# Sample's latent attention moved between the prompt's expert rows of a two-layer decoder step on one Trainium2 core

## The chip, the cores and the metric

The kernel runs on one core of a Trainium2 chip. The time is that of one execution on the device in microseconds (us). The core's engines work side by side, each in its own order, and wait for each other on semaphores: PE (TensorE: matrix products; transposes are products with the identity), DVE (VectorE), ACT (ScalarE), POOL (GpSimd) and SP (SyncE, which issues loads and stores). POOL issues the gathers of expert rows, since their addresses lie in a table in the core's memory. 16 DMA engines carry all transfers.

## The reference

One inference step of two layers, in 32-bit floats, for 512 Prompt tokens (one sequence) and 64 Sample tokens (8 sequences of 8). Layer 0 mixes tokens by latent attention, layer 1 by a sliding window; after each stands PEER, a mixer of single-neuron experts. Cut to what the change touches (pages of 128 past keys, 4096 past keys for each sequence of Sample; D = 1024, 16 heads, a latent row of 256 and a rotated key of 32 numbers):

```python
def mla_sample(...):
    q_nope, q_pe, ckv, kpe = mla_project(h, ...)
    keys_ckv = concatenate([cache_ckv[page_table], ckv])     # 4096 + 8 rows of 256
    keys_kpe = concatenate([cache_kpe[page_table], kpe])     # 4096 + 8 rows of 32
    q_lat = einsum('bqhn,lhn->bqhl', q_nope, w_uk)
    s = (q_lat @ keys_ckv + q_pe @ keys_kpe) * MLA_SCALE     # masked
    o_lat = softmax(s) @ keys_ckv
    return einsum('bqhl,lhd->bqhd', o_lat, w_uv) @ w_o

def peer(h, w_q, sub_keys, u_tab, v_tab):                    # per token
    s_top, i_top = top_k(q . sub_keys, 16)                   # 8 heads, 2 halves
    best_s, experts = top_k(all 256 sums of a head, 16)      # 8 x 16 = 128 experts
    gates = softmax(best_s)
    act = gelu(h . u_tab[experts])                           # 128 rows of 1024
    return sum((gates * act) * v_tab[experts])               # 128 rows of 1024
```

Each of the four mixers is preceded by a normalisation with shift and scale and followed by a gate; these three are a product of a conditioning vector (9 of them: Prompt's and Sample's 8) with `w_mod`, 1024 x 6144 for each layer. A token of Sample needs Sample's attention output before its own PEER begins; Prompt's tokens do not need it.

## The kernel before

Tokens lie 128 to a partition axis: four tiles of Prompt and a fifth for Sample (its 64 tokens doubled to 128 rows). The program is a row of stages, each of which is a block of its own that begins when all engines have ended the one before.

- `modulation` (four times, of which two are `modulation_from_rows`): shift, scale and gate of one mixer. It loads 12 MB of `w_mod` in six chunks of 2 MB (L229), multiplies (L238), adds bias and gain and spreads the nine rows over the tokens. For layer 1 the rows are made beforehand, in the first expert stage (`ahead`, L1712 and L1904), stored as `mod_rows` and read back.
- `mla`: projection, Prompt's attention, Sample's queries, then `mla_sample`, then `project_out` over five tiles. `mla_sample` goes over 8 sequences of 9 parts: eight parts of four pages (512 keys) and a ninth of the 64 new keys. For a part PE turns the pages (12 transposes, L894 and L895), ACT and DVE copy them out of PSUM (L969, L970, L1011), PE makes scores (L906 to L908), DVE their maximum (L1019), ACT the exponentials (L975), PE turns those (L920), DVE copies (L1043), PE multiplies with the pages (L932), DVE copies the part's result (L1026). POOL joins the nine parts of a sequence (L873 to L876). SP loads the pages four buffers ahead.
- `peer_keys`: queries and keys of five tiles, top 16 of each half. 
- `peer_mix`: the experts. A *slot* is one expert row for each of the 128 tokens of a tile: a gather of 128 x 1024 numbers (512 KB) from the U table (L1724), and one from the V table (L1730). 4 x 128 slots of Prompt and 64 of Sample, 576 in all, in *groups* of 8 in rings of 8 buffers for U and 8 for V. On DVE a dot (L1756) of each U row with the token; after 128 of them one gelu on ACT (L1872), the coefficients on DVE (L1806) and a diagonal matrix for each slot on ACT (L1880); on PE two matmuls (L1921, L1922; each appears as two records in the trace) add the diagonal times the V row to two banks of PSUM. So V rows come 18 groups behind U rows (`BEHIND = SLOTS + LAG`): the stage begins with U rows alone and ends with V rows alone. Between groups DVE ranks one head of the next tile at a time (L1492 to L1500), and then numbers its experts (`key_numbers`, L1769 to L1777).

The order on every engine is that of the text; nothing but buffers and semaphores moves it. POOL's order is given by these lines (each row waits for its buffer, `px_u_free` or `px_v_free`):

```python
            for it in range(ALL + BEHIND):
                if it < ALL:
...
                    u_rows(it)
                if it >= BEHIND:
...
                    v_rows(it - BEHIND)
```

## Time and profile before

| | |
|---|---|
| median of 3 runs | 5503.19 us (5495.0 to 5516.94) |
| the profiled execution | 5492.06 us |
| its span in the trace | 5490.2 us |
| mean granted TensorE clock | 0.839 of 2.4 GHz |
| busy: PE, DVE, POOL, ACT | 4062.5, 2654.7, 2535.1, 878.3 us |
| read from HBM | 1357 MB, 248 GB/s over the span |

Stages, from the span's start: setup to 23 us, modulation to 92, latent projection and Prompt's attention to 468, Sample's queries to 484, `mla_sample` to 996, `project_out` to 1088, modulation to 1160, layer 0's keys to 1361, layer 0's experts to 3047, modulation from rows to 3083, window attention to 3590, modulation from rows to 3615, layer 1's keys to 3815, layer 1's experts to 5470, final norm to the end. A share of busy time is to be read stage by stage, since each stage has another limit. A busy PE may run at half clock: the granted clock stands beside it.

### The profile page before, as it was taken

Reading aid. Unit: us, or ns where it says so; the run is one execution under the profiler, and the core shown is the slowest. Engines: PE = TensorE matmul, PEld = TensorE weight load, DVE = VectorE, ACT = ScalarE, POOL = GpSimd, SP = SyncE. Lnnn points to the kernel's source line nnn. Section 1 sums busy time; section 2 is a strip of 40 time slices with the busy share of each in tenths; the row PEclk is TensorE's granted clock in tenths of the full one; section 3 lists DMA queues with packets and bytes.
Section 4 is the critical chain, followed back from the end, with each engine's and each line's share of the span. In section 5 each row is a group of like instructions: output and inputs, shape, how many; then the busy total and the mean of one; then the engine's idle time right before and its main releaser. Section 6 shows DMA issues by size and latency. Waiting matters only on the chain. (4 is left out here: it accounts for less than half of the span.)

```text
span 5490.2 us, 49877 instructions
## 1 busy us (share of the span) xinstructions
PE 4062.5 (74%) x11193; PEld 1926.9 (35%) x11193; DVE 2654.7 (48%) x6349; ACT 878.3 (16%) x2261; POOL 2535.1 (46%) x2472
## 2 busy tenths in 40 slices
PE   6777999787617787777899588766017787787898
PEld 2444555334102333333343245334003333333342
DVE  1153333138786556566410236248886565565400
ACT  1122222011001111111121012011001111111121
POOL 0000211000677777777755000000877777777754
PEclk8898999888758888988899775778558888888899
DMA  4001332121999999999998300121899999999986
GB/s 167 6 0 38 81 81 79 62 93 61 382 332 394 390 410 385 408 410 387 409 333 298 134 4 5 47 76 51 305 349 401 395 410 393 409 387 404 404 305 244
DMA packets 488610, 1362.70 MB, mean 248 GB/s; under 512 B 83699, under 2 KB 157501, under 8 KB 488452
## 3 DMA queue, kind: packets, MB, share of 16 engines
q0 software_dynamic: 331776, 1208.11, 57.3%
q1 hardware_dynamic: 156510, 153.30, 8.8%
q14 instruction: 86, 0.70, 0.0%
q8 instruction: 22, 0.36, 0.0%
q10 hardware_dynamic: 216, 0.22, 0.0%
HBM read 1357.02 MB, written 5.87 MB: 248 GB/s over the span
## 5 line engine op out<-in xcount | busy, mean ns | idle before, releaser
L1921 PE MATMUL bank<-px_v,px_d 128*128 128x512 f32 (+1 forms) x2304 | 1331.8, 663 | 881.7 <-DMA px_v<-in_peer_v,px_experts 881.6
L1756 DVE SCALAR_TENSOR_TENSOR px_u<-px_u,h 128x1024 f32<-128x1024 f32 x1152 | 1401.3, 1226 | 972.1 <-DMA px_u<-in_peer_u,px_experts 928.1
L1724 POOL DMA_INDIRECT px_u<-in_peer_u,px_experts x1152 | 1266.8, 1100 | 405.0 <-issue 346.1
L1730 POOL DMA_INDIRECT px_v<-in_peer_v,px_experts x1152 | 1135.1, 985 | 495.1 <-PE bank L1922 248.6
L1922 PE MATMUL bank<-px_v,px_d 128*128 128x512 f32 (+1 forms) x2304 | 1273.4, 636 | 0.0
L1921 PEld LDWEIGHTS bank<-px_v,px_d 128*128 128x128 f32 (+1 forms) x2304 | 460.2, 205 | 1540.7 <-issue 1540.7
L1880 ACT ACTIVATE px_d<-ident,px_coef 128x128 f32<-128x128 f32 x1024 | 408.5, 402 | 2114.5 <-PE bank L1922 2093.3
L1922 PEld LDWEIGHTS bank<-px_v,px_d 128*128 128x128 f32 (+1 forms) x2304 | 467.0, 203 | 652.2 <-issue 652.2
L1621 PE MATMUL bank<-pk_hT,pk_w 128*128 128x512 f32 x512 | 230.0, 603 | 0.0
L1718 POOL MEMSET px_zero<- 128x512 f32 x2 | 1.1, 525 | 394.3 <-POOLq L1528 394.3
L1904 PE MATMUL bank<-px_v,cT 128*9 128x512 f32 x192 | 109.8, 739 | 81.8 <-DMA px_v<-in_w_mod 81.8
L863 POOL COPY sa_qb<-qlT 128x128 f32 (+1 forms) x8 | 2.3, 292 | 334.1 <-PE bank L912 334.0
L1543 POOL TENSOR_TENSOR pk_rms_inv<-pk_squares,stat 128x5 f32<-128x5 f32 x2 | 0.4, 200 | 318.0 <-ACT junk L1554 318.0
L1813 DVE TENSOR_TENSOR px_y<-bank,mod 128x512 f32<-128x512 f32 (+1 forms) x20 | 12.8, 683 | 277.8 <-PE bank L1924 277.8
L1621 PEld LDWEIGHTS bank<-pk_hT,pk_w 128*128 128x128 f32 x512 | 96.9, 194 | 110.2 <-issue 110.2
L1019 DVE TENSOR_REDUCE sa_ntop<-bank 128x1 f32<-128x512 f32 (+1 forms) x72 | 46.1, 640 | 177.0 <-PE bank L908 176.7
L1806 DVE TENSOR_TENSOR px_coef<-px_gelus,px_e 128x128 f32<-128x128 f32 (+1 forms) x12 | 3.2, 268 | 247.6 <-ACT px_gelus L1872 247.1
L932 PE MATMUL bank<-sa_kv,sa_probsT 128*128 128x256 f32 x512 | 120.7, 379 | 0.0
L1256 POOL COPY wt_qs<-qkv 128x1024 f32 x4 | 4.2, 1042 | 239.5 <-POOLq L1299 141.5
L894 PE MATMUL bank<-ident,sa_kv 128*128 128x128 f32 x512 | 92.1, 282 | 29.3 <-DMA sa_kv<-in_cache_mla_kpe 28.9
L1236 PE MATMUL bank<-sp_w,sp_hT 128*128 128x512 f32 x240 | 105.7, 601 | 5.9 <-DVE qkv L1203 5.1
L238 PE MATMUL bank<-m_w,cT 128*9 128x512 f32 x192 | 88.3, 618 | 28.1 <-DMA m_w<-in_w_mod 28.1
(322 smaller groups left out, 4224.5 us busy)
## 6 DMA issues: line engine op xcount, KB each, us to landing
sa_kv<-in_cache_mla_ckv SPq DMA_DIRECT2D x256, 128.0 KB, 2.0
m_w<-in_w_mod SPq DMA_DIRECT2D x12, 2048.0 KB, 8.3
px_v<-in_w_mod SPq DMA_DIRECT2D x12, 2048.0 KB, 19.8
px_u<-in_peer_u,px_experts POOLq DMA_INDIRECT x1152, 6.6
px_v<-in_peer_v,px_experts POOLq DMA_INDIRECT x1152, 6.5
pk_w<-in_peer_w_q SPq DMA_DIRECT2D x32, 512.0 KB, 3.6
sp_w<-in_swa_w_qkv SPq DMA_DIRECT2D x1, 6144.0 KB, 18.4
sa_kv<-in_cache_mla_kpe SPq DMA_DIRECT2D x256, 16.0 KB, 1.7
```

The source lines that it names most:

```text
L238: last = pe.matmul(bank[n % 2][0:DB + 1, :], cT[:, c, :], w[n % 2][:, c, :], start=(c == 0), stop=(c == DC - 1))
L894: pe.transpose(bank[c][:, j * P:(j + 1) * P], kv[slot][:, j, c * P:(c + 1) * P], ident[:])
L932: last = pe.matmul(out[:, 0:KL], probsT[g % 2][:, j * P:(j + 1) * P], kv[g % KR][:, j, 0:KL], start=(j == 0), stop=(j == GP - 1))
L1236: last = pe.matmul(bank[2 + n][:], hT[:, c, :], w[:, c, n * 512:(n + 1) * 512], start=(c == 0), stop=(c == DC - 1))
L1621: pe.matmul(wide[:], w[p][:, c, :], hT[:, c, 0:SEQ], start=(c == 0), stop=(c == DC - 1))
L1724: pool.indirect_dma_start(ur[r][:], None, u_tab, offset(ap=experts[:, it * RING + r:it * RING + r + 1], axis=0)).then_inc(u_in[r], 16)
L1730: pool.indirect_dma_start(vr[r][:], None, v_tab, offset(ap=experts[:, it * RING + r:it * RING + r + 1], axis=0)).then_inc(v_in[r], 16)
L1756: nc.vector.scalar_tensor_tensor(out=ur[r][:], in0=ur[r][:], scalar=1.0, in1=h2[:, t, :], op0=ALU.mult, op1=ALU.mult, accum_out=dots[:, t, ...
L1880: nc.scalar.activation(diag[r][:, 0:shape.shape[1]], shape[:], ACT.Copy, scale=coef[:, bass.ds(j * ND + r, 1)]).then_inc(S_d, 1)
L1904: last = pe.matmul(bank[4 + odd][0:DB + 1, :], cT[:, c, :], w[odd][:, c, :], start=(c == 0), stop=(c == DC - 1))
L1921: pe.matmul(lo[0:rows, :], diag[r][:, 0:rows], vr[v][:, 0:512], start=False, stop=False)
L1922: pe.matmul(hi[0:rows, :], diag[r][:, 0:rows], vr[v][:, 512:D], start=False, stop=False).then_inc(S_vf, 1)
```

## The change

- `mla_sample` is no stage any more. Sample's queries and keys are kept aside, and `peer_rows`, which takes the place of `peer_mix` in both layers, carries the latent work in layer 0 as single steps between the slots of Prompt: 16 steps in 21 slots, four steps for a part (turn; scores and maximum; exponentials and the product of the part before; turn the exponentials and copy the product). All copies of pages go to ACT, the join to DVE.
- In slots 384 to 511 Sample's output projection, its normalisation and its PEER keys follow, as single steps, one key half in three slots; its 64 slots of experts come last, as before. `project_out` and layer 0's `peer_keys` do Prompt's four tiles alone.
- `peer_rows` has rings of 6 for U and 6 for V, and makes gelu and coefficients for each group of 8. V rows are issued one group behind U rows; a slot's diagonal is made 10 slots and its mix 12 slots behind its dot. In layer 0, up to slot 384, the row of slot 3 of each 8 is not mixed by PE but summed by DVE (`weigh`), 14 slots behind its dot.
- All `w_mod` products are made once, at the start (`modulation_rows`): 24 chunks of 2 MB in six rounds of four, each of the four in a strip of 32 columns of PE's array; the rows go to `mod_rows` in HBM. `load_modulation` (four times) reads them, spread over the tokens.

The diff, cut to its core:

```diff
-def modulation(nc, a, sbuf, sem, bank, cT, sel, mod, layer, sub):
+def modulation_rows(nc, a, sbuf, sem, bank, cT, mod_rows):
...
+            for r in range(ROUNDS):
+                for j in range(STRIPS):
+                    pe.wait_ge(w_in[r % 2][j], 16 * (r // 2 + 1))
...
+                for c in range(DC):
+                    for j in range(STRIPS):
+                        last = pe.matmul(bank[STRIPS * (r % 2) + j][strip(j), :], cT[:, c, :], w[r % 2][j][:, c, :],
+                                         start=(c == 0), stop=(c == DC - 1))
...
-def mla_sample(nc, a, sbuf, sem, bank, ident, ckv, ckvT, kpeT, qlT, qpT, wuv, o_tok):
...
-def peer_mix(nc, a, sbuf, sem, bank, x, ident, mod, layer, h2, best, key, ranks, ahead):
+def peer_rows(nc, a, sbuf, sem, bank, x, ident, mod, junk, stat, layer, h2, best, key, ranks, mod_rows, landed, latent=None):
...
+    RG = 8
+    RU, RV, RD = RING, RING, 8
...
+    DIAG_AT, SUM_AT, MIX_AT = 10, 14, 12
+    ST = NTP * HK - HK
...
+    summed = lambda slot: latent is not None and slot < ST and slot % RG == 3
...
+        def latent_steps(now):
+            return range(-(-16 * now // 21), min(-(-16 * (now + 1) // 21), 4 * (PARTS + 1)))
...
+            for g in range(GROUPS + 1):
+                if g < GROUPS:
...
+                    for slot in range(g * RG, (g + 1) * RG):
+                        if slot >= RU:
+                            pool.wait_ge(S_uf, slot - RU + 1)
+                        rows(u_tab, ur[slot % RU], slot, u_in[slot % RU])
+                if g >= 1:
+                    for slot in range((g - 1) * RG, g * RG):
...
+                                pool.wait_ge(S_vf, mixed_to[gone + 1])
+                        rows(v_tab, vr[slot % RV], slot, v_in[slot % RV])
...
+            for now in range(ALL + MIX_AT + 1):
+                if now < ALL:
+                    dot(now)
...
+                if now % RG == 1 and RG <= now <= ALL + RG:
+                    coefs(now // RG - 1)
+                if now >= SUM_AT and summed(now - SUM_AT):
+                    weigh(now - SUM_AT)
...
+                    if 16 <= at < 16 + 8 * PH and at % 8 == 0:
+                        rank(t + 1, at // 8 - 2)
```

Order on POOL, layer 0's expert stage once both rings are full, before: `px0_u0` to `px0_u7` are the buffers of U rows, `px0_v` those of V rows, and the wait is for a buffer to be free.

```order
L1730 DMA px0_v<-in_peer_v,px0_experts 128x1024 [waits px0_v_free] x8
L1724 DMA px0_u0<-in_peer_u,px0_experts 128x1024 [waits px0_u_free]
L1724 DMA px0_u1<-in_peer_u,px0_experts 128x1024 [waits px0_u_free]
L1724 DMA px0_u2<-in_peer_u,px0_experts 128x1024 [waits px0_u_free]
L1724 DMA px0_u3<-in_peer_u,px0_experts 128x1024 [waits px0_u_free]
L1724 DMA px0_u4<-in_peer_u,px0_experts 128x1024 [waits px0_u_free]
L1724 DMA px0_u5<-in_peer_u,px0_experts 128x1024 [waits px0_u_free]
L1724 DMA px0_u6<-in_peer_u,px0_experts 128x1024 [waits px0_u_free]
L1724 DMA px0_u7<-in_peer_u,px0_experts 128x1024 [waits px0_u_free]
L1730 DMA px0_v<-in_peer_v,px0_experts 128x1024 [waits px0_v_free] x8
```

And now, the third group of U rows and the V rows of the group before:

```order
L1556 DMA px0_u4<-in_peer_u,px0_experts 128x1024 [waits px0_u_free]
L1556 DMA px0_u5<-in_peer_u,px0_experts 128x1024 [waits px0_u_free]
L1556 DMA px0_u0<-in_peer_u,px0_experts 128x1024 [waits px0_u_free]
L1556 DMA px0_u1<-in_peer_u,px0_experts 128x1024 [waits px0_u_free]
L1556 DMA px0_u2<-in_peer_u,px0_experts 128x1024 [waits px0_u_free]
L1556 DMA px0_u3<-in_peer_u,px0_experts 128x1024 [waits px0_u_free]
L1556 DMA px0_u4<-in_peer_u,px0_experts 128x1024 [waits px0_u_free]
L1556 DMA px0_u5<-in_peer_u,px0_experts 128x1024 [waits px0_u_free]
L1556 DMA px0_v2<-in_peer_v,px0_experts 128x1024 [waits px0_v_free]
L1556 DMA px0_v3<-in_peer_v,px0_experts 128x1024 [waits px0_v_summed]
L1556 DMA px0_v4<-in_peer_v,px0_experts 128x1024 [waits px0_v_free]
L1556 DMA px0_v5<-in_peer_v,px0_experts 128x1024 [waits px0_v_free]
```

The blocks of eight have stayed, while the buffers repeat after six: the last two rows of a block wait for buffers that the first two of the same block filled, and one V row in eight waits for DVE's sum (`px0_v_summed`).

Order on DVE around the ranking of one head (`cand` to `all_places`), layer 0, before: it comes after the eighth dot of a group.

```order
L1756 SCALAR_TENSOR_TENSOR px_u,px_dots<-px_u,h_0 128x1024
L1756 ISA [waits px0_u_in7]
L1756 SCALAR_TENSOR_TENSOR px_u,px_dots<-px_u,h_0 128x1024
L1492 ISA x2
L1492 TENSOR_TENSOR cand<-best 128x256
L93 ISA
L1494 MAX head_best<-cand 128x8 [waits px0_rank_step,px0_iota_in]
L93 REGISTER_ALU
L1495 MAX_INDEX head_place<-head_best,cand 128x8 [waits px0_rank_step,px0_iota_in]
L93 REGISTER_ALU
L1496 MATCH_REPLACE rest<-head_best,cand 128x256 [waits px0_rank_step,px0_iota_in]
L93 REGISTER_ALU
```

And now, with the latent steps (`px_ntop`, `px_room`) near it, over 12 rows:

```order
L1590 SCALAR_TENSOR_TENSOR px_u,px_dots<-px_u,h_0 128x1024 [waits u_in4]
L1253 TENSOR_TENSOR cand<-best 128x256
L1255 MAX head_best<-cand 128x8 [waits px0_rank_step]
L1256 MAX_INDEX head_place<-head_best,cand 128x8 [waits px0_rank_step]
L1257 MATCH_REPLACE rest<-head_best,cand 128x256 [waits px0_rank_step]
L1258 MAX head_best<-rest 128x8 [waits px0_rank_step]
L1259 MAX_INDEX head_place<-head_best,rest 128x8 [waits px0_rank_step]
L1260 COPY all_best<-head_best 128x16 [waits px0_rank_step]
L1261 COPY all_places<-head_place 128x16
L1590 SCALAR_TENSOR_TENSOR px_u,px_dots<-px_u,h_0 128x1024 [waits u_in5,px0_rank_step]
L1615 TENSOR_TENSOR px_coef<-px_gelus,px_e 128x8 [waits px0_v_summed,px0_diag_ready,px0_gelu]
L1604 SCALAR_TENSOR_TENSOR px_acc<-px_v,px_coef,px_acc 128x1024 [waits px0_v_summed,px0_coef,v_in3]
```

The ranking stands behind the first dot of a group (buffer 4) and ahead of the second (buffer 5), then come the coefficients of the group before and the summed V row.

Order on PE, layer 0's expert stage, before: nothing but mixes, two matmuls for each slot, each slot behind its V row and its diagonal matrix.

```order
L1921 MATMUL bank0<-px0_v,px0_d0 128x512 [waits px0_v_in0,px0_diag_ready,px0_zeroed]
L1922 MATMUL bank1<-px0_v,px0_d0 128x512
L1917 REGISTER_ALU
L1921 MATMUL bank0<-px0_v,px0_d1 128x512 [waits px0_v_in1,px0_diag_ready,px0_zeroed]
L1922 MATMUL bank1<-px0_v,px0_d1 128x512
L1917 REGISTER_ALU
L1921 MATMUL bank0<-px0_v,px0_d2 128x512 [waits px0_v_in2,px0_diag_ready,px0_zeroed]
L1922 MATMUL bank1<-px0_v,px0_d2 128x512
```

And now (`px_room` holds pages, their turned copies and the exponentials; `qlT` and `qpT` are Sample's queries):

```order
L1911 MATMUL bank<-px_v,px_d 128x512 [waits v_in2,px0_diag_ready]
L1912 MATMUL bank<-px_v,px_d 128x512
L1932 MATMUL bank<-px_room,qlT 128x512 [waits px0_kT_ready]
L1933 MATMUL bank<-px_room,qlT 128x512
L1934 MATMUL bank<-px_room,qpT 128x512
L1911 MATMUL bank<-px_v,px_d 128x512 [waits v_in3,px0_diag_ready]
L1912 MATMUL bank<-px_v,px_d 128x512
L1911 MATMUL bank<-px_v,px_d 128x512 [waits v_in4,px0_diag_ready]
L1912 MATMUL bank<-px_v,px_d 128x512
L1945 MATMUL bank<-ckvS,px_room 128x256 [waits px0_part_done,px0_probsT_ready]
L1951 MATMUL bank<-ident,px_room 128x128 [waits px0_probs_ready]
L1951 MATMUL bank<-ident,px_room 128x128 x3
```

Between mixes stand the scores of a part (L1932 to L1934), the product of the part before (L1945) and the turned exponentials (L1951), each behind a wait for ACT.

## Rows read from the trace of the kernel before

**Rows 1.** the page's part 2: DMA busy share in 40 slices, tenths

```profile
DMA  4001332121999999999998300121899999999986
```

**Rows 2.** windows: length, busy us (instructions) by engine, clock, DMA share, GB/s

```profile
23.00:92.00 69.00, 62.25 (x120) 15.21 (x120) 9.44 (x13) 3.52 (x6) 0.00 (x0) 0.89 0.42 151
484.00:996.00 512.00, 444.27 (x2072) 284.30 (x2072) 178.51 (x409) 122.20 (x298) 78.92 (x65) 0.96 0.28 75
996.00:1088.00 92.00, 76.74 (x200) 35.72 (x200) 13.05 (x15) 5.14 (x11) 0.00 (x0) 0.92 0.21 71
1088.00:1160.00 72.00, 62.17 (x120) 15.50 (x120) 9.43 (x13) 5.97 (x11) 0.00 (x0) 0.83 0.43 149
1160.00:1361.00 201.00, 171.88 (x728) 106.80 (x728) 143.35 (x768) 34.57 (x96) 1.37 (x2) 0.89 0.16 47
2800.00:2900.00 100.00, 100.00 (x235) 44.27 (x234) 0.00 (x0) 23.57 (x59) 54.91 (x59) 1.00 0.86 305
3047.00:3083.00 36.00, 0.00 (x0) 0.00 (x0) 9.36 (x8) 4.92 (x9) 0.00 (x0) 0.50 0.63 182
3226.00:3420.00 194.00, 163.81 (x544) 111.94 (x544) 125.13 (x512) 61.31 (x216) 5.55 (x8) 0.54 0.00 1
3590.00:3615.00 25.00, 0.00 (x0) 0.00 (x0) 9.36 (x8) 3.95 (x7) 0.00 (x0) 0.50 0.54 156
3815.00:4000.00 185.00, 3.78 (x4) 1.18 (x4) 157.65 (x289) 0.31 (x1) 137.44 (x98) 0.51 0.78 266
4600.00:5000.00 400.00, 309.48 (x613) 130.65 (x612) 230.85 (x415) 63.92 (x155) 307.08 (x306) 0.86 1.01 398
```

**Rows 3.** lines, 4600:5000: xcount | busy us, mean ns | idle before

```profile
L1756 DVE SCALAR_TENSOR_TENSOR px_u<-px_u,h 128x1024 f32<-128x1024 f32 x152 | 186.3, 1226 | 158.2 <-DMA px_u<-in_peer_u,px_experts 152.9
L1724 POOL DMA_INDIRECT px_u<-in_peer_u,px_experts x154 | 156.9, 1019 | 46.9 <-issue 46.9
L1730 POOL DMA_INDIRECT px_v<-in_peer_v,px_experts x152 | 151.2, 995 | 46.3 <-issue 43.6 <-PE bank L1922 2.7
```

**Rows 4.** waits, 4600 to 5000 us: us in total, times, longest

```profile
DVE px_u L1756 <- DMA px_u<-in_peer_u,px_experts: 152.9, 27, 10.5
PE bank L1921 <- DMA px_v<-in_peer_v,px_experts: 90.5, 19, 7.6
```

**Rows 5.** timeline, layer 1's first row: start and length in us

```profile
3833.62 1.04 POOL L1724 DMA_INDIRECT px_u<-in_peer_u,px_experts  x1 [16.46 <-DVE px_experts L1789]
3837.94 1.23 DVE L1756 SCALAR_TENSOR_TENSOR px_u<-px_u,h 128x1024 f32<-128x1024 f32 x1 [4.60 <-DMA px_u<-in_peer_u,px_experts]
```

**Rows 6.** timeline of VectorE, one head's ranking: its first and last instruction

```profile
4405.01 0.42 DVE L1492 TENSOR_TENSOR cand<-best 128x256 f32 x1
...
4408.60 0.17 DVE L1500 COPY all_places<-head_place 128x16 uint32 x1
```

**Rows 7.** timeline of GpSimd and VectorE, a group of rows beside key numbers

```profile
4572.26 2.29 DVE L1775 TENSOR_TENSOR px_hot<-px_ijf,px_iota 128x2048 f32<-128x2048 f32 x1
4572.42 2.94 POOL L1724 DMA_INDIRECT px_u<-in_peer_u,px_experts  x1 [0.30 <-issue]
4575.67 2.03 POOL L1724 DMA_INDIRECT px_u<-in_peer_u,px_experts  x1 [0.30 <-issue]
...
4598.51 0.94 POOL L1724 DMA_INDIRECT px_u<-in_peer_u,px_experts  x1 [0.30 <-issue]
```

**Rows 8.** timeline of TensorE, mixes after a pause

```profile
2213.48 2.05 PE L1921 MATMUL bank<-px_v,px_d 128*128 128x512 f32 x2 [5.59 <-DMA px_v<-in_peer_v,px_experts]
...
2216.66 1.02 PE L1921 MATMUL bank<-px_v,px_d 128*128 128x512 f32 x2
```

**Rows 9.** the page's part 6: DMA issues, KB each, median us to landing

```profile
sa_kv<-in_cache_mla_ckv SPq DMA_DIRECT2D x256, 128.0 KB, 2.0
m_w<-in_w_mod SPq DMA_DIRECT2D x12, 2048.0 KB, 8.3
px_u<-in_peer_u,px_experts POOLq DMA_INDIRECT x1152, 6.6
```

## What was predicted before the changed kernel ran

> **What bounds the kernel now.** I began with the page's row of DMA shares by slice [rows 1]: two long stretches of nines (the two expert stages, 1361 to 3047 us and 3815 to 5470 us) and a low stretch between. The table of windows [rows 2] then gives each stage its limit. From 484 to 996 us, Sample's latent attention, TensorE is busy 444.27 of 512 us at a granted clock of 0.96 of 2.4 GHz while the DMA engines are at 0.28. From 4600 to 5000 us, the steady part of an expert stage, the DMA engines are at 1.01 and 398 GB/s, TensorE at 309 of 400 us. So one stage has idle DMA and the other has idle TensorE, and the change lays the first over the second.
>
> The steady part does 613 mix records; a slot (one U row and one V row for 128 tokens) has four, so 613 / 4 = 153 slots in 400 us: 2.61 us a slot, **20.9 us per group of 8**. At its end, where only V rows are left (2800 to 2900 us), it is 235 records in 100 us with TensorE always busy: **1.70 us a slot** at the full clock. At its head only U rows come (3815 to 4000 us) at 266 GB/s. The lines and waits of the steady part [rows 3, 4] say the same: VectorE waits 152.9 us and TensorE 90.5 us for rows, and each of the 306 issues on GpSimd is 1.00 to 1.02 us plus 0.30 between issues: 16 of them are 20.9 us too. DMA and GpSimd are both full there, so nothing that is added to either is hidden.
>
> **The change part by part**, against the profiled execution's span of 5490.2 us; its own time is 1.9 us more, the median of the runs 11.1 us above that, so 13 us are added at the end.
>
> *Latent stage out of its place*: minus 512 us [rows 2]. *Its projection and keys*: the output projection and layer 0's keys do four tiles instead of five. Of 92 us a fifth less a fixed part: minus 15. Of 201 us: minus 35. The fifth tile's work goes into the expert stage (below).
>
> *Modulation*: four stages of 69, 72, 36 and 25 us [rows 2], 202 us, become one stage that loads all 24 chunks of 2 MB and four short loads of finished rows. The first of the old stages moves 151 GB/s at a share of 0.42, hence 360 GB/s at a full share: 50.3 MB / 360 = 140 us, with about 23 us of first landing (8.3 us a chunk [rows 9]), additions and stores 163. If the four column strips of the array do not work at once, TensorE decides: at most 62.25 / 6 = 10.4 us a chunk, 249 us. I take 163, since the old 10.4 also holds matmuls that spread rows over partitions and that go. The four loads: 3.1 MB is 9 us at the full rate and 20 at the 156 GB/s of 3590 to 3615; I take 13.5, together 54. So 217 against 202: plus 15 (minus 20 to plus 130). Renewing semaphores more often: plus 8, an estimate below the 25 to 36 us of the stages that hold it now.
>
> Base: 5490 - 512 - 15 - 35 + 15 + 8 = **4951 us**, if the two expert stages kept their 1686 and 1655 us. They will not.
>
> *The rings.* Six rows each for U and V instead of eight, 8 U then 8 V issues on GpSimd. Now the seventh and eighth V row of a group wait for mixes of V rows issued just before them, and the seventh and eighth U row for dots of U rows issued just before. That is a chain in each group: V0 issued, landed, mixed, V6, V7, next U0, landed, dot, dot, U7, V0. A landing is 4.3 us alone (issue at 3833.62, dot at 3837.94 [rows 5]) and 6.6 in the median [rows 9]; a mix after a pause 3.2 us (2213.48 to 2216.66 [rows 8]), a running one 1.70, middle 2.5; an issue 1.25; a dot 1.23 [rows 3], about 1.29 with its read-out (an estimate). Plain group: 2 x 6.5 + 2.5 + 3 x 1.25 + 2 x 1.29 = **21.8 us**, just above the DMA bound of 20.9. In half the groups of a tile VectorE ranks one head for the next tile, and does it between those two dots: 4405.01 to 4408.77, 3.76 us [rows 6]. With a landing of 5.5, as the queue is then emptier, 2 x 5.5 + 2.5 + 3.75 + 2.58 + 3.76 = 23.6; I take **24.0** (bounds 21.2 and 26.3). Two groups per tile hold the key numbers: before, such a group takes 4598.51 - 4572.42 = **26.1 us**, with U issues stretched to 2.94 and 2.03 us beside the long VectorE operations [rows 7]. Mean of a tile: (8 x 24.0 + 2 x 26.1 + 6 x 21.8) / 16 = 23.4.
>
> *Layer 1* has no latent work: 27 fill + 64 x 23.4 + 8 x 21.8 + 20 tail = 1719 against 1655: **plus 64**. The old long tail of V rows alone is gone (good), the denser cycle is slower per slot (bad).
>
> *Layer 0, latent phase.* 21 slots carry 16 latent steps, so 1.52 parts per group over 47.25 groups. Bounds for a group: DMA 20.9 plus four pages a part (0.90 MB a group, 2.3 us at 398 GB/s): 23.2. TensorE 7 x 1.70 + 1.52 x 444.27 / 72 = 21.3 at the full clock (one row in eight is summed by VectorE: 1.23 us there, not in the chain). VectorE 8 x 1.29 + 1.2 + 1.52 x 2.5 (178.51 / 72), rank: below 19. GpSimd 20.9 as before; its joins go to VectorE. The 256 pairs of page loads stand on SP's queue, past nothing that the expert rows need, and each lands in 2.0 us [rows 9] four buffers ahead: nothing. What is new is order: a mix stands behind a latent step on TensorE (6.17 / 4 = 1.5 us), and a dot behind a maximum that itself waits for that step's scores (about 1 us); behind it on VectorE wait the next dots, and on GpSimd the U rows they free. So the chain grows by 2.5: 24.3 plain, 26.5 with rank, 28.6 with key numbers; mean 25.9, with eight joins of about 5 us half covered **26.5** (bounds 23.2 and 30). The scalar engine's extra work has its slack there.
>
> Then 16.75 groups with Sample's own projection and keys, 24.0; 8 groups of Sample's rows, 22. Stage: 27 + 47.25 x 26.5 + 16.75 x 24.0 + 8 x 22 + 20 = 1877 against 1686: **plus 191**. Sum: 4951 + 191 + 64 = 5206, and 13: **5220 us**.
>
> **Rivals.** *The chain is covered (A).* If landings stay near 5 us the DMA engines decide in every group: 27 + 47.25 x 23.2 + 24.75 x 20.9 + 20 = 1660, and 47 + 72 x 20.9 = 1552. 4951 - 26 - 103 + 13 = **4835 us**. For it: the steady part before is at 1.01 with the same issue order. Against it: it has eight buffers, and key groups at 26.1 already. Half-way cases reach 5050.
>
> *GpSimd's issues are stretched (B), the slower side.* In the U-only head, dots run beside issues without a pause and 98 issues take 137.44 us, 1.40 each [rows 2]; with 0.30 that is 1.71, 16 of them 27.3 us. VectorE is now denser in every group. At 27.5 in layer 1 and 29.5 in the latent phase: 1686 becomes 27 + 1394 + 16.75 x 28 + 8 x 27.4 + 20 = 2129, 1655 becomes 2026, sum 4951 + 443 + 371 + 13 = **5780 us**. It makes the kernel slower than before from 2.0 us per group above my values on (284 us over 144 groups). Against it: in the steady part, with dots at 186 of 400 us, issues are 1.00 to 1.02 [rows 3]. The Trainium skill, "SBUF — State Buffer", section "Who interferes with whom", has VectorE and GpSimd share one port pair by an exclusive lock, whole instructions long, taken by a VectorE instruction with two SBUF inputs against GpSimd reads; rows 7 agree (2.94 beside a 2.29 us operation), rows 3 do not for dots, which have two inputs as well. By that rule every issue would wait for a dot, and the time would be B's.
>
> *TensorE at 1.2 GHz (C).* The prompt stage of 3226 to 3420 us is busy 163.81 of 194 us and is granted 0.54 [rows 2]. At that clock TensorE's 21.3 us a latent group become 42.6, so 47.25 x 16.1 = 760 us more: **5980 us**. Against it: the latent stage itself had 0.96 and the steady part 0.86.
>
> *The strips do not overlap (D)*: 249 instead of 163, **5305 us**, inside the range.
>
> **How the numbers follow.** Forecast (5060 to 5440, with D) 0.60; A and half-way 0.24, mostly 4900 to 5050; B from half its size on 0.11; C 0.03; rest 0.02. Range **4900 to 5480**. A measurement here tells 0.5% (27 us) from no change. Faster by more: 0.60 less 0.02, 0.24: 0.82; within: 0.05; slower: 0.13. The likeliest time is 5220.
>
> **What would show it.** The latent stage absent, and the first expert stage near 1880 us; 26 us between first U issues of successive groups in it, 23 to 24 in layer 1, where DMA share is about 0.87 instead of 1.01; GpSimd's V issues waiting for mixes and U issues for dots, right after a rank; modulation 160 us once. Wrong if the DMA share in layer 1 is 1.0 (then A), if issues average over 1.25 us (B), or if the granted clock in the latent phase is below 0.8 (C).

## The result and the profile after

The changed kernel takes 5578.87 us in the median (5569.92 to 5595.43, 4 runs) against 5502.67: a ratio of 1.0139, with a 95% interval of 1.0107 to 1.0171. It is slower by 76 us. The prediction said 5220 us, 4900 to 5480, and faster. The profiled execution has a span of 5579.4 us at a mean clock of 0.819.

The page's part 2 of the changed kernel, slices of 139 us (tenths busy; last row GB/s):

```profile
PEclk7799897989989989888879558967887787787788
DMA  9300118999989889999970011168898898898897
GB/s 350 116 6 0 59 55 298 316 319 327 324 296 328 315 306 326 362 339 323 341 286 13 0 50 42 51 245 308 323 325 308 321 334 306 320 325 311 309 338 284
```

The gap of the old row [rows 1] is smaller by the latent stage, and both expert stages are at 8 and 9 instead of 9: mostly 300 to 340 GB/s instead of mostly 380 to 410. The windows of the changed kernel in the latent phase and in layer 1's expert stage (same columns as [rows 2]):

```profile
1300.00:2300.00 1000.00, 798.06 (x2399) 396.86 (x2399) 547.86 (x1061) 293.21 (x632) 641.55 (x552) 0.90 0.91 321
4300.00:4900.00 600.00, 370.31 (x735) 156.53 (x734) 280.14 (x520) 66.33 (x211) 413.89 (x368) 0.80 0.89 321
```

Against 4600 to 5000 us of before, layer 1 has a DMA share of 0.89 for 1.01, 321 GB/s for 398, and 735 mix records in 600 us, four to a slot: 3.27 us a slot for 2.61. The groups of that stage, and what its engines waited for in the same 600 us (engine, line, waited for: us in total, times, longest):

```profile
L1911 PE MATMUL bank<-px_v,px_d 128*128 128x512 f32 x367 | 220.9, 687 | 223.1 <-DMA px_v<-in_peer_v,px_experts 201.4 <-ACT px_d L1814 21.6
L1590 DVE SCALAR_TENSOR_TENSOR px_u<-px_u,h 128x1024 f32<-128x1024 f32 x183 | 219.4, 1224 | 319.8 <-DMA px_u<-in_peer_u,px_experts 317.7
L1556 POOL DMA_INDIRECT px_v<-in_peer_v,px_experts x184 | 211.1, 1147 | 94.0 <-PE bank L1912 49.5 <-issue 44.5
L1556 POOL DMA_INDIRECT px_u<-in_peer_u,px_experts x184 | 204.0, 1109 | 92.4 <-issue 50.9 <-DVE px_u L1590 41.5
```

```profile
DVE px_u L1590 <- DMA px_u<-in_peer_u,px_experts: 317.7, 44, 15.1
PE bank L1911 <- DMA px_v<-in_peer_v,px_experts: 201.4, 20, 14.9
POOL px_v L1556 <- PE bank L1912: 49.5, 38, 2.7
POOL px_u L1556 <- DVE px_u L1590: 41.5, 17, 5.4
```

VectorE's wait for U rows is 317.7 us in 600 for 152.9 in 400 [rows 4], TensorE's for V rows 201.4 for 90.5. New are GpSimd's own waits: 49.5 us for mixes and 41.5 us for dots. GpSimd waits for the engines that wait for its rows.

From its first to its last instruction in the trace, layer 0's expert stage now lasts 2055 us (1685 before) and layer 1's 1922 (1655 before), where 1877 and 1719 were expected. All other stages together went from 2151 to 1602 us, 549 less, where the prediction had 512 + 15 + 35 - 15 - 8 = 539. What was missed lies in the two expert stages.

### The profile page after: what moved, and what is told of

It reads as the page before. It is cut to its first block and busy times, and to the rows that moved or that the text cites. A ratio compares the mean times of both kernels' runs of the same rounds, so it can differ in the third digit from the quotient of the medians.

```text
span 5579.4 us, 41330 instructions
## 1 busy us (share of the span) xinstructions
PE 3852.7 (69%) x10889; PEld 1857.9 (33%) x10889; DVE 2626.9 (47%) x6470; ACT 960.7 (17%) x2555; POOL 2679.7 (48%) x2407
## 5 line engine op out<-in xcount | busy, mean ns | idle before, releaser
L1556 POOL DMA_INDIRECT px_v<-in_peer_v,px_experts x1152 | 1331.3, 1156 | 686.8 <-PE bank L1912 424.1
L1911 PEld LDWEIGHTS bank<-px_v,px_d 128*128 128x128 f32 (+1 forms) x2208 | 430.2, 209 | 1740.5 <-issue 1088.5
L1912 PEld LDWEIGHTS bank<-px_v,px_d 128*128 128x128 f32 (+1 forms) x2208 | 455.6, 206 | 649.1 <-issue 649.1
L1814 ACT ACTIVATE px_d<-ident,px_coef 128x128 f32<-128x128 f32 x976 | 329.2, 391 | 1440.5 <-DVE px_coef L1615 1422.3
L1693 DVE TENSOR_REDUCE px_ntop<-bank 128x1 f32<-128x512 f32 (+1 forms) x72 | 45.9, 638 | 365.0 <-PE bank L1934 364.5
L1943 PE MATMUL bank<-px_room 128*128 128x256 f32 x512 | 123.4, 384 | 0.0
L271 PE MATMUL bank<-mr_w,cT 128*9 128x512 f32 x384 | 55.3, 740 | 95.5 <-DMA mr_w<-in_w_mod 95.5
L1943 PEld LDWEIGHTS bank<-px_room 128*128 128x128 f32 x512 | 98.7, 194 | 45.9 <-issue 35.5
L1923 PE MATMUL bank<-ident,px_room 128*128 128x128 f32 x512 | 95.3, 288 | 24.3 <-DMA px_room<-in_cache_mla_kpe 24.3
L1932 PE MATMUL bank<-px_room,qlT 128*128 128x512 f32 x128 | 77.3, 688 | 41.6 <-ACT px_room L1828 41.6
L1590 DVE DVE_READ_ACCUMULATOR px_u<-px_u,h 128x1 f32 x1152 | 94.0, 82 | 0.0
```

The source lines that it names most:

```text
L271: last = pe.matmul(bank[STRIPS * (r % 2) + j][strip(j), :], cT[:, c, :], w[r % 2][j][:, c, :], start=(c == 0), stop=(c == DC - 1))
L1556: pool.indirect_dma_start(ring[:], None, table, offset(ap=experts[:, slot:slot + 1], axis=0)).then_inc(landed, 16)
L1590: nc.vector.scalar_tensor_tensor(out=u[:], in0=u[:], scalar=1.0, in1=h2[:, tile_of(slot), :], op0=ALU.mult, op1=ALU.mult, accum_out=dots[: ...
L1693: kd.step(nc.vector.tensor_reduce(ntop[:, b % 2, g:g + 1], src, AX_X, ALU.max, negate=True))
L1814: nc.scalar.activation(diag[n % RD][:, 0:shape.shape[1]], shape[:], ACT.Copy, scale=coef[:, slot % KEEP:slot % KEEP + 1]).then_inc(S_d, 1)
L1911: pe.matmul(bank[0][0:m, :], d[:, 0:m], v[:, 0:512], start=first, stop=last)
```

## The experiments

Two theories stood against each other at first. **R**: eight rows issued in a block on a ring of six wait for themselves, so a group lasts as long as the loop of issue, landing, use and free buffer. **S**: GpSimd's issues are longer beside VectorE's dense work (1.13 and 1.16 us in the mean for 1.10 and 0.99), and that is the pace. After the first run came **R2**, the same kind of loop through VectorE's sum, against **L**, the latent steps as such.

Each edit is to the changed kernel unless it says otherwise. A *group* is the time from one group's first U issue to the next one's, read from the trace; "latent" is the mean of groups 1 to 46 of layer 0, "layer 1" of its groups 1 to 62. The changed kernel has 29.0 and 26.5 us.

**e1_turns: U and V in turn.** On GpSimd:

```diff
+    LV = 8
...
-                    for slot in range(g * RG, (g + 1) * RG):
...
-                        rows(u_tab, ur[slot % RU], slot, u_in[slot % RU])
-                if g >= 1:
-                    for slot in range((g - 1) * RG, g * RG):
...
-                        rows(v_tab, vr[slot % RV], slot, v_in[slot % RV])
...
+            for slot in range(ALL + LV):
+                if slot < ALL:
...
+                    rows(u_tab, ur[slot % RU], slot, u_in[slot % RU])
+                if slot >= LV:
+                    v_row(slot - LV)
```

> GpSimd issues U and V rows in turn (U of slot s, then V of slot s - 8) instead of eight and eight; rings of six, the latent steps, ranking and all sums stay. Theory R (a block of eight on a ring of six waits for itself: landing, mix, dot in a chain of 24.8 us in a plain group of layer 1): the chain goes, a group falls to the 16 issues, 20.5 to 22 us in layer 1 and 23 to 25 us in the latent phase; the kernel takes 4900 to 5080 us. Theory S (issues on GpSimd are stretched by VectorE, from 1.00 to 1.14 us, and this sets the pace): the order makes no difference to the number or length of issues, groups stay at 25 to 27 us, the kernel at 5500 to 5600 us.

5452.14 us, ratio 0.991 (0.9893 to 0.9926): faster than before, but less than theory R had it. Layer 1's groups fell from 26.5 to 22.8 us as R says; the latent ones rose to 32.7. GpSimd's waits in 1300 to 2300 us, and one of them in the timeline, with the U issue just before it (start and length in us):

```profile
POOL px_v L1557 <- DVE px_acc L1606: 300.7, 28, 17.2
```

```profile
1505.26 1.46 POOL L1557 DMA_INDIRECT px_u<-in_peer_u,px_experts  x1 [0.30 <-issue]
1517.96 0.94 POOL L1557 DMA_INDIRECT px_v<-in_peer_v,px_experts  x1 [11.24 <-DVE px_acc L1606]
1515.18 1.23 DVE L1592 SCALAR_TENSOR_TENSOR px_u<-px_u,h 128x1024 f32<-128x1024 f32 x1
...
1516.41 1.28 DVE L1606 SCALAR_TENSOR_TENSOR px_acc<-px_v,px_coef,px_acc 128x1024 f32<-128x1024 f32 x1
```

A V issue stands 11.24 us until VectorE has summed the row six slots before; that sum (1516.41) stands 14 slots behind its dot, so behind the dot (1515.18) of the very U row that GpSimd issued just before this V row (1505.26), and here behind a ranking as well. The summed row is no wait in blocks; in turns it closed a loop of its own.

**e2_ring8: rings of eight in layer 1.**

```diff
-    RU, RV, RD = RING, RING, 8
+    RU = RV = RD = 8 if layer else RING
+    RD = 8
...
```

> Rings of eight for U and V in layer 1 alone (there is room without the latent buffers), with the order of eight and eight kept; layer 0 as it is. Theory R: layer 1's groups fall from 24.8 (plain) and 27.2 us (with ranking) to 21 to 22.5 us, its stage by 64 x 4 to 5 us, 250 to 330 us, the kernel to 5250 to 5330 us. Theory S: issues are still stretched, less than 60 us. If neither, and the pauses of TensorE at half clock are the cost: plain groups fall by about 2 us, 120 us.

5323.33 us, within R's range. Layer 1's groups fell to 22.8 us (plain 21.6, with ranking 23.2), the latent ones stayed at 29.2. Its window in layer 1, and the line of GpSimd's V issues there:

```profile
3900.00:5000.00 1100.00, 779.50 (x1551) 329.57 (x1550) 598.82 (x1142) 136.45 (x441) 864.85 (x772) 0.84 0.98 368
L1558 POOL DMA_INDIRECT px_v<-in_peer_v,px_experts x387 | 470.2, 1215 | 118.0 <-issue 109.5 <-PE bank L1914 8.5
```

The DMA share is 0.98, and 772 issues keep GpSimd busy 864.85 of 1100 us, which with 0.30 between issues is all of the time. V issues are longer than in the changed kernel (1.215 for 1.147 us) and the groups are 3.7 us shorter: the length of the issues does not set the pace of the changed kernel (theory S falls for that), it is the next bound, together with the DMA engines.

**e3_rank3: the ranking behind the fourth dot.**

```diff
-                    if 16 <= at < 16 + 8 * PH and at % 8 == 0:
+                    if 16 <= at < 16 + 8 * PH and at % 8 == 3:
```

> The ranking of a head stands behind the fourth dot of a group instead of the first, so that the eighth U row of the group no longer waits for it; all else stays. Theory R: the groups with ranking (56 of 144) lose 2.0 to 2.4 us of their 27.2 and 29.5, the kernel 110 to 135 us: about 5450 us. Theory S: ranking costs by stretching issues wherever it stands: 5560 to 5590 us.

5421.76 us, 157 us less, somewhat more than R's 110 to 135. In layer 1 the groups with ranking fell from 27.2 to 24.5 us, to the plain ones' 24.7. They come from the block of U rows, where the wait before the eighth U issue fell from 2.8 to 0.3 us and that issue itself from 1.76 to 1.03 us in the mean (below); 0.5 of the two came back elsewhere.

**e4_nolatent: no latent attention for Sample** (its output projection is left out too).

```diff
-        peer(nc, a, sbuf, sem, bank, x, ident, mod, mod_rows, stat, rstd, junk, 0, landed, latent)
...
+            peer(nc, a, sbuf, sem, bank, x, ident, mod, mod_rows, stat, rstd, junk, 0, landed, None)
```

> Leaves out Sample's latent attention and its output projection; Sample's keys are again made in layer 0's key stage (35 us more there), and all V rows are mixed by TensorE. If the latent steps cost 2.5 us a group as the prediction had it: layer 0's groups fall from 28.8 to 26.3 us as in layer 1, its expert stage by 120 to 150 us, the kernel to 5460 to 5500 us. If the rings set the pace of layer 0 alone and the latent steps are hidden: 5570 to 5610 us. If the latent steps are the bound of layer 0: its groups fall below 24 us, the kernel under 5300 us.

5492.69 us. Layer 0's groups fell from 29.0 to 26.6 us, the same as layer 1's 26.5 in that run. So the latent steps and VectorE's sums, which this edit takes away as well, cost 2.4 us a group, about 114 us in 47 groups, where the prediction took 2.5 for the steps. Against e6_nosum, which has the steps without the sums (28.5), the steps alone are 1.9 us. Laying the latent stage into the expert stage works; the expert stage it is laid into is the slow part.

**e5_turns10: in turns, V ten slots behind U, the sum 12 behind its dot.** On top of e1_turns:

```diff
-    DIAG_AT, SUM_AT, MIX_AT = 10, 14, 12
-    LV = 8
+    DIAG_AT, SUM_AT, MIX_AT = 10, 12, 12
+    LV = 10
```

> U and V rows in turn as before this run (e1_turns), but V ten slots behind U instead of eight, and VectorE's sum 12 slots behind its dot instead of 14. In e1_turns the groups of the latent phase rose from 28.8 to 32 us, and GpSimd waited 300.7 us in 1000 for the summed row (28 times, 10.7 us each), while layer 1's groups fell from 26.3 to 22.6. Theory R2 (the same kind of loop: a V row waits for the sum of the row six slots before, which stands behind a dot whose U row was issued too late): the wait goes, the latent phase falls to 24 to 26 us a group, the kernel to 5070 to 5180 us. Theory L (the latent steps, in order between dots and mixes, hold the phase at 28 or more whatever the rows do): 5300 us or more.

4986.61 us (4974.12 to 4996.51), ratio 0.9065 (0.905 to 0.908): 520 us less than before and below R2's range. Latent groups 24.3 us, layer 1's 22.1. Its windows in the latent phase and in layer 1, and GpSimd's waits for mixes and for sums in the latent phase (700 us):

```profile
1300.00:2000.00 700.00, 630.22 (x1976) 315.31 (x1975) 458.63 (x878) 251.54 (x532) 529.56 (x456) 0.97 1.01 374
3800.00:4200.00 400.00, 285.35 (x579) 100.87 (x578) 228.03 (x436) 50.67 (x165) 311.87 (x290) 0.98 0.99 380
POOL px_v L1557 <- PE bank L1914: 24.3, 33, 7.1
POOL px_v L1557 <- DVE px_acc L1606: 11.5, 5, 4.6
```

In the latent phase the DMA engines are at 1.01 and TensorE is busy 630.22 of 700 us at 0.97: both idle resources of before are used at once. The wait for the sum is 11.5 us for 200.4 in the same stretch of e1_turns. Theory L falls.

**e6_nosum: blocks of eight, no sums on VectorE.**

```diff
-    summed = lambda slot: latent is not None and slot < ST and slot % RG == 3
+    summed = lambda slot: latent is not None and slot < ST and slot % RG == 8
```

> The changed kernel with blocks of eight, but TensorE mixes all rows and VectorE sums none (that part of the change undone). Theory R: in blocks the summed row is no wait (it doesn't show among GpSimd's); one more mix of 1.7 us a group stands before the row that frees the seventh and eighth buffer only where it comes first in the block, so 0 to 1 us a group more, the kernel 5580 to 5630 us. If the sum's 1.2 us on VectorE were in the chain: 5520 to 5560 us.

5558.99 us: 20 us less, where R expected the same or more. Latent groups 28.5 for 29.0. This is one execution, and the difference, 0.36%, is less than the executions of the changed kernel differ by (5569.92 to 5595.43): the sum may cost a little in blocks, a gain from it doesn't show.

**e7_turns_nosum: e1_turns with that edit of e6_nosum.**

> e1_turns without VectorE's sums: TensorE mixes all rows; V eight slots behind U. Theory R2: the 10.7 us wait of each group goes with the sum, and what stays is the wait for a mix: 24 to 26.5 us a group in the latent phase, the kernel 5090 to 5220 us. Theory L: 28 us or more, 5300 us or more.

5093.46 us; latent groups 25.4 for e1_turns' 32.7. The wait for the sum was the 7 us. GpSimd still waited 70.3 us in 700 for mixes.

**e8_warm: TensorE kept busy between groups, layer 1.**

```diff
                         mix(now - MIX_AT)
+                    if latent is None and (now - MIX_AT) % RG == RG - 1:
+                        for _ in range(8):
+                            pe.matmul(bank[4][:], ident[:], h2[:, 0, 0:512], start=True, stop=True)
```

> The changed kernel, in layer 1 with eight more matmuls (128x512 each, of no use, into a bank that is free there) behind the last mix of each group, so that TensorE does not pause for 8.6 us before the next group's first mix. Theory R, where the term for the mix after a pause was too small: the first mixes take 1.7 instead of 3.4 to 3.7 us, the seventh V row goes out 1.7 to 2 us earlier, a plain group of layer 1 falls from 24.8 to 23 us, the kernel to 5440 to 5470 us. If landings alone set it: no change, 5570 to 5590 us.

5540.86 us, 38 us less. TensorE's timeline over the same groups as below:

```profile
4483.48 7.03 PE L2013 MATMUL bank<-h,ident 128*128 128x512 f32 x16
4492.24 1.10 PE L1911 MATMUL bank<-px_v,px_d 128*128 128x512 f32 x2 [1.73 <-DMA px_v<-in_peer_v,px_experts]
...
4494.04 1.02 PE L1911 MATMUL bank<-px_v,px_d 128*128 128x512 f32 x2
```

The first mix is now at full clock (granted 1.00 from 4492.24 to 4494.04, which is 1.80 us; in the changed kernel 0.53 from 4505.63 to 4508.99, 3.36 us). Plain groups fell from 24.8 to 23.2 us, as R says, but those with ranking stayed at 27.3: in these the seventh V row waits for GpSimd's own stretched issues first, so that the mix is not late. So the kernel gained about a third of what was expected: 1.65 us in some 30 plain groups are 50 us.

**e9_turns10_nosum: e5_turns10 without sums.**

> e5_turns10 (turns, V ten slots behind U) without VectorE's sums: TensorE mixes every row. It parts the two edits of e5_turns10 and shows what the sums are worth where the rows set the pace. If the sums are worth the mix they save TensorE in the latent phase (1.7 us a group, TensorE at 90% there): 47 x 1 to 1.7 us, 5030 to 5070 us. If only V's distance counts: 4970 to 5000 us.

4971.32 us; latent groups 24.2. V's distance (eight to ten slots, 5093.46 to 4971.32) was worth 122 us; VectorE's sums are worth nothing here either.

**e10_turns10_ring8: e5_turns10 with rings of eight in layer 1.**

> e5_turns10 with rings of eight in layer 1. Theory R: with rows in turn the rings of six hold nothing up any more, layer 1 is at GpSimd's 16 issues and at the DMA engines' rate (22 us a group, DMA share 0.99), so nothing changes: 4965 to 5000 us. If rings still held: 0.5 to 1.5 us a group, 4880 to 4950 us.

5011.15 us, 11 us above R's range; layer 1's groups 22.4 for 22.1. With rows in turn two more buffers do not help: the ring was a bound only together with the blocks.

**e11_gaps: a memset behind each dot, layer 1.**

```diff
                                                accum_out=dots[:, slot % KEEP:slot % KEEP + 1]).then_inc(S_uf, 1)
+                if latent is None:
+                    nc.vector.memset(gap[:, slot:slot + 1], 0.0)
```

> The changed kernel, in layer 1 with one memset of one column (no input, of no use) behind each dot on VectorE, so that dots no longer start 1.15 us apart without a pause. In groups with ranking three issues of GpSimd (U7, V0, V1) take 1.8 to 2.0 us where such dots run, against 0.94 elsewhere. Theory S (the dots without a pause hold the issues up): these issues fall to 1.0 to 1.3 us and the 32 groups with ranking lose 1.5 to 2.5 us, the kernel 45 to 80 us: 5500 to 5535 us. If it is the dots as such, pause or not: 5575 to 5600 us.

5553.13 us. It did not do what it was made for. VectorE's and GpSimd's timelines in a group with ranking:

```profile
4272.78 1.22 DVE L1591 SCALAR_TENSOR_TENSOR px_u<-px_u,h 128x1024 f32<-128x1024 f32 x1
4272.80 0.06 DVE L1594 MEMSET px_gap<- 128x1 f32 x1
...
4273.93 1.28 DVE L1591 SCALAR_TENSOR_TENSOR px_u<-px_u,h 128x1024 f32<-128x1024 f32 x1
...
4275.15 1.21 DVE L1591 SCALAR_TENSOR_TENSOR px_u<-px_u,h 128x1024 f32<-128x1024 f32 x1
4273.96 0.93 POOL L1557 DMA_INDIRECT px_v<-in_peer_v,px_experts  x1 [0.30 <-issue]
4275.20 1.98 POOL L1557 DMA_INDIRECT px_v<-in_peer_v,px_experts  x1 [0.31 <-issue]
```

The memset runs 0.02 us after the next dot has begun, beside it; dots still start 1.15 to 1.22 us apart, and one V issue of two is still 1.98 us. Its time is in neither theory's range. What did change is that more issues got ahead of a dot, like the one at 4273.96: it began 0.03 us after the dot's start, took 0.93 us, and the dot took 1.28 for 1.22. In layer 1 of this run 86 issues did so, in the changed kernel 16. What makes an issue long is settled further below, from the traces.

**e12_turns12: in turns, V 12 slots behind, diagonal 12, mix and sum 14.**

> Rows in turn, V twelve slots behind U, a slot's diagonal 12, its mix and VectorE's sum 14 slots behind its dot (e5_turns10: 10, 10, 12, 12). What counts for a V row is that the mix or sum of the row six before is done when its issue comes up: the sum stands 14 slots behind, V's issue 12 + 6 behind, four slots between, as in e5_turns10 (12 and 10 + 6). Theory R2: same pace, 4960 to 5010 us. If a greater distance as such gave more cover to the latent steps: under 4950 us.

5030.26 us, 44 us above e5_turns10 and 20 us past R2's range; latent groups 24.6, layer 1's 22.5. A greater distance brings nothing. It is one execution; the 0.3 to 0.4 us a group are not explained.

## Why the prediction was wrong

The base held, and so did the sizes of the latent and the ranking steps. What failed is one step: **the chain of a plain group, put at 21.8 us.** It measured 24.8 us. Here is such a group of layer 1 in the changed kernel, GpSimd's issues of U0 and U7, V0 and V5 to V7, the next U0 and V0, then the mix and the dot between them:

```profile
4488.21 0.94 POOL L1556 DMA_INDIRECT px_u<-in_peer_u,px_experts  x1 [0.30 <-issue]
...
4497.63 1.05 POOL L1556 DMA_INDIRECT px_u<-in_peer_u,px_experts  x1 [0.30 <-issue]
4498.99 1.16 POOL L1556 DMA_INDIRECT px_v<-in_peer_v,px_experts  x1 [0.30 <-issue]
...
4505.95 0.94 POOL L1556 DMA_INDIRECT px_v<-in_peer_v,px_experts  x1 [0.30 <-issue]
4509.43 0.94 POOL L1556 DMA_INDIRECT px_v<-in_peer_v,px_experts  x1 [2.54 <-PE bank L1912]
4511.14 0.94 POOL L1556 DMA_INDIRECT px_v<-in_peer_v,px_experts  x1 [0.78 <-PE bank L1912]
4512.39 0.94 POOL L1556 DMA_INDIRECT px_u<-in_peer_u,px_experts  x1 [0.30 <-issue]
...
4523.10 1.05 POOL L1556 DMA_INDIRECT px_v<-in_peer_v,px_experts  x1 [0.30 <-issue]
4505.63 2.04 PE L1911 MATMUL bank<-px_v,px_d 128*128 128x512 f32 x2 [8.63 <-DMA px_v<-in_peer_v,px_experts]
4518.06 1.23 DVE L1590 SCALAR_TENSOR_TENSOR px_u<-px_u,h 128x1024 f32<-128x1024 f32 x1 [13.22 <-DMA px_u<-in_peer_u,px_experts]
```

- V0 at 4498.99, its mix at 4505.63: 6.64 us, as taken (6.5). The mix is done and V6 goes out at 4509.43, 3.80 us later, for which 2.5 was taken as the middle of 3.2 and 1.70 [rows 8]. Nearly every group begins with a pause of TensorE of 8 to 11 us here, so the row after a pause was the one to take, and V7 stands behind the second mix, 1.71 us instead of 1.25. e8_warm took the slow mix away: 1.65 us of a plain group.
- U0 at 4512.39 to V0 at 4523.10: 10.7 us, 10.33 taken as landing, two dots and an issue. But eight U issues have to go out one after another in between, which is 8 x 1.25 = 10.0 us by themselves and 10.7 with the stretched ones. Two chains of about equal length were there, landing and queue; the longer decides. In the mean of 27 plain groups the eight issues are 1.3 us longer than eight of 0.94, and the block takes 11.4.
- Sum, in the mean of the 27 plain groups of layer 1: V0 to the mix 6.3 (6.5 taken), mix to V6 3.9 (2.5), V6 to V7 2.0 (1.25), V7 to U0 1.2 (1.25), U0 to V0 11.4 (10.3): 24.8 for 21.8.

With ranking the prediction added 2.2 us to the plain group (24.0); the trace has 27.16, which is 2.3 more than plain (24.82): that step's size was right, on a plain group that was too short. In such a group:

```profile
4263.52 1.76 POOL L1556 DMA_INDIRECT px_u<-in_peer_u,px_experts  x1 [2.62 <-DVE px_u L1590]
4265.58 1.99 POOL L1556 DMA_INDIRECT px_v<-in_peer_v,px_experts  x1 [0.30 <-issue]
4267.87 1.98 POOL L1556 DMA_INDIRECT px_v<-in_peer_v,px_experts  x1 [0.30 <-issue]
4257.61 1.23 DVE L1590 SCALAR_TENSOR_TENSOR px_u<-px_u,h 128x1024 f32<-128x1024 f32 x1 [14.82 <-DMA px_u<-in_peer_u,px_experts]
4258.76 0.42 DVE L1253 TENSOR_TENSOR cand<-best 128x256 f32<-128x256 f32 x1
...
4262.01 1.23 DVE L1590 SCALAR_TENSOR_TENSOR px_u<-px_u,h 128x1024 f32<-128x1024 f32 x1
...
4263.24 1.22 DVE L1590 SCALAR_TENSOR_TENSOR px_u<-px_u,h 128x1024 f32<-128x1024 f32 x1
...
4265.53 1.22 DVE L1590 SCALAR_TENSOR_TENSOR px_u<-px_u,h 128x1024 f32<-128x1024 f32 x1
...
4267.82 1.22 DVE L1590 SCALAR_TENSOR_TENSOR px_u<-px_u,h 128x1024 f32<-128x1024 f32 x1
```

U7's buffer is that of the second dot (4262.01), which the ranking holds back, so U7 goes out 2.62 us late, as foreseen. Not foreseen: after the ranking the rows lie ready, dots run without a pause, and U7, V0 and V1 take 1.76, 1.99 and 1.98 us on GpSimd instead of 0.94. Each of these issues begins early in a dot (V0 at 4265.58 in the dot that starts at 4265.53) and ends 0.81 to 0.82 us after that dot's end (4265.58 + 1.99 = 4267.57; 4265.53 + 1.22 = 4266.75). In the kernel before, issues beside dots of the same length take 0.97 to 0.99 us (VectorE's and GpSimd's timeline of the kernel before):

```profile
4586.14 1.23 DVE L1756 SCALAR_TENSOR_TENSOR px_u<-px_u,h 128x1024 f32<-128x1024 f32 x1
...
4587.44 1.23 DVE L1756 SCALAR_TENSOR_TENSOR px_u<-px_u,h 128x1024 f32<-128x1024 f32 x1
4587.21 0.97 POOL L1730 DMA_INDIRECT px_v<-in_peer_v,px_experts  x1 [0.30 <-issue]
4588.49 0.99 POOL L1730 DMA_INDIRECT px_v<-in_peer_v,px_experts  x1 [0.30 <-issue]
```

They end 0.81 us after a dot's end too (4587.21 + 0.97 = 4588.18; 4586.14 + 1.23 = 4587.37), but they began in its last 0.2 us. So it isn't the spacing of the dots that counts, but where in a dot an issue begins: it is held until the dot has ended. In the 14 traces together 13965 issues began during a dot; 11721 of them ended 0.80 to 0.83 us after it, 1672 began in its last 0.16 us and took 0.94 us, and 465 began in its first 0.05 us and were not held. The same holds for all 360 issues that began well inside a TENSOR_TENSOR of 2.29 us (such as those of [rows 7]), which has two inputs as a dot has; 171 beside a TENSOR_REDUCE of 2.29 us, which has one, took 0.94 us in the median, as this one of the kernel before did:

```profile
4576.91 2.29 DVE L1777 TENSOR_REDUCE px_num<-px_hot 128x128 f32<-128x2048 f32 x1
4578.00 0.94 POOL L1724 DMA_INDIRECT px_u<-in_peer_u,px_experts  x1 [0.30 <-issue]
```

The Trainium skill, "SBUF — State Buffer", section "Who interferes with whom", has VectorE and GpSimd share a port pair by an exclusive lock, lets a VectorE instruction with two SBUF inputs contend with a GpSimd instruction that reads SBUF, and infers that a tensor_tensor does not hold back the writing of descriptors. The trace agrees with the lock, for dots as well (11721 of 13965), and disagrees with the inference (360 of 360); the measurement decides.

The prediction took the mean of 1.00 to 1.02 us [rows 3] as a sign that dots hold nothing up, and held that by the lock the time would be B's. Both are misread: in the kernel before 1034 of 1092 issues that began in a dot end 0.80 to 0.83 us after it, but a held issue waits only for what is left of the dot, and there the median one took 0.98 us. The issues of a group (16) are 1.6 us longer than 16 of 0.94 in layer 1 before and 3.0 us in the changed kernel.

Key groups: 32.2 us for 26.1, one per tile (the second one is 25 to 26). The 26.1 was measured where a ring of eight let the issues go on beside the key numbers [rows 7]; with six, U7 waits 5.4 us for them, and takes 1.76 us, and U6 2.6 us.

The latent phase: 2.5 us a group was added; e4_nolatent shows 2.4 with the sums, 1.9 without them. The size was about right. Modulation: the new stage ends at 172 us of the trace, 149 us after the 23 of the setup, for 163, and the four loads take about 69 us for 54; that the sum is right (218 for 217) is luck, since the two misses cancel. Rival D did not happen: the stage's 384 matmuls keep TensorE busy 55 us in all.

So a group was 2.5 us dearer than taken in the latent phase (29.0 for 26.5), 3.3 in the 17 groups behind it (27.3 for 24.0) and 3.1 in layer 1 (26.5 for 23.4); the last eight groups of a layer, 24.7 and 24.9, were 2.7 and 3.1 dearer. Less some 20 us a stage by which the beginning and the end of the rows were shorter, this is 178 us in layer 0 and 203 in layer 1. The other stages came out 8 us below the forecast, and so the span is 373 us above the forecast's 5206. The prediction itself had written that 2.0 us per group over its values would make the kernel slower, but it tied that case to one cause, rival B, and gave the range no room for a chain that was simply longer. B's mechanism is there, at a smaller size: issues are 1.13 and 1.16 us in the mean, not 1.40, and it shares in the 11.4 us of the U block; but it is not what the loss comes from, since in e2_ring8 issues are about as long (1.11 us in layer 1 for 1.13) in groups of 22.8 us. Rival C did not happen: the granted clock in the latent phase is 0.90. Rival A, the DMA engines as the bound, did not come with this change, but e5_turns10 reaches its state (share 1.01 and 0.99), at 4972 us for 4835. In its layer 1, at 22 us a group, GpSimd's 290 issues (311.87 us busy, and 0.30 us between them) fill the 400 us as well; which of the two holds it there no run separates.

What the runs establish: the loss lies in the order of eight and eight on rings of six. More buffers (e2) or another order (e1 in layer 1, e5 in both) take it away where they apply, and the ranking in another place (e3) takes away the ranking's share.

## What to carry to other kernels

Before a ring is made smaller than the block in which it is filled, write down the loop that this closes (issue, landing, use, free, next issue) with the worst row of each step and beside it the queue that must be issued meanwhile; the longer of the two is the pace, and a small error is multiplied by the number of blocks. Two streams that share an in-order queue are better issued in turn, with each stream's issue standing several slots behind the use that frees its buffer. When work is laid into another stage's idle time, look first at whether that stage keeps its pace; here the guest and its sums cost 2.4 us a group and the rebuilt host 3.5 (26.5 us a group of layer 1, where its old stage had 1655 / 72 = 23.0 in the mean).

## What the runs showed of the hardware

- A gather's issue on GpSimd takes 0.94 us by itself. One that begins during a VectorE operation with two inputs in SBUF is held until that operation ends, and ends 0.81 us later (11721 of 13965 issues that began in a dot, 360 of 360 in a TENSOR_TENSOR of 2.29 us); a TENSOR_REDUCE of 2.29 us, with one input, held none of 171 for its length (0.94 us in the median, 1.20 at most).
- After a pause of TensorE of 8.6 us the first mix of a group took 3.36 us at a granted clock of 0.53, where one in a row takes 1.72 at 1.00; with 7 us of matmuls of no use in the pause it took 1.80 at 1.00.
- A memset of one column on VectorE ran beside the dot that follows it, 0.06 us long, and put no pause between dots.
